# Reordered steps on four engines in the attention of two layers, with each group of the first half begun by its shortest query tile

**Profile.** The page is one execution under the profiler, slowest core; times in us unless marked ns, Lnnn a source line. Parts: engine busy times, 40 slices in busy tenths (PEclk is TensorE's granted clock), DMA queues, the critical chain, the costliest instruction groups (busy, mean ns, idle before and its releaser), DMA issues.

```text
span 2186.8 us, 33083 instructions
## 1 busy us (share of the span) xinstructions
PE 2127.4 (97%) x12329; PEld 1793.0 (82%) x12329; DVE 1438.2 (66%) x2224; ACT 940.0 (43%) x1875; POOL 1292.3 (59%) x752
## 2 busy tenths in 40 slices
PE   6999999999999999999999999999999999999997
PEld 4788888787899988897667898888897677888886
DVE  6834877654666592874637677677955627777676
ACT  3254663112556510544744555412555725455312
POOL 5756404766477687853556545577663657444675
PEclk9999999999999999999999999999999999999998
DMA  8322103422133233231102222322220112223221
GB/s 320 153 85 97 57 23 114 175 79 94 60 115 110 104 140 135 97 116 40 40 20 80 94 113 80 116 97 88 101 88 33 40 39 97 97 78 116 97 97 58
DMA packets 32777, 206.79 MB, mean 95 GB/s; under 512 B 4080, under 2 KB 4336, under 8 KB 11632
## 3 DMA queue, kind: packets, MB, share of 16 engines
q1 hardware_dynamic: 32192, 200.27, 25.0%
q10 hardware_dynamic: 432, 4.46, 0.5%
HBM read 202.61 MB, written 2.10 MB: 94 GB/s over the span
## 4 chain that ended last, share of the span: by engine, by line
PE 84%; issue 5%; DVE 4%; POOL 3%; ACT 1%; DVEq 1%; POOLq 1%; DMA 0%; ACTq 0%; SPq 0%
PE PS L1300 18%; PE PS L1302 17%; PE PS L1301 17%; PE PS L1555 3%; PE PS L1557 3%; PE PS L1556 3%; PE PS L1631 2%; PE PS L1632 2%; PE PS L1633 2%; PE PS L1779 2%; PE PS L1791 2%; PE PS L1430 2%; PE PS L1432 2%; PE PS L1433 2%; PE PS L1805 1%
## 5 line engine op out<-in xcount | busy, mean ns | idle before, releaser
L1000 POOL TENSOR_TENSOR w_hi<-raw,zero_c 128x512 fp32r<-128x512 f32 (+1 forms) x131 | 267.2, 2058 | 316.1 <-PE PS L1302 314.8
L1004 POOL TENSOR_TENSOR w_lo<-raw,w_hi 128x512 fp32r<-128x512 f32 (+1 forms) x131 | 346.8, 2667 | 5.5
L1300 PE MATMUL PS<-b_hi,w_hi 128*128 128x512 f32 x512 | 203.1, 397 | 0.9 <-POOL w_lo L1279 0.9
L1301 PE MATMUL PS<-b_lo,w_hi 128*128 128x512 f32 x512 | 203.0, 396 | 0.0
L1302 PE MATMUL PS<-b_hi,w_lo 128*128 128x512 f32 x512 | 203.0, 396 | 0.0
L3627 DVE TENSOR_TENSOR b_lo<-a_all,b_hi 128x512 fp32r<-128x512 f32 x44 | 162.5, 3733 | 49.2 <-ACT b_hi L2746 49.2
L1300 PE MATMUL PS<-f_hi,w_hi 128*128 128x512 f32 x448 | 177.6, 396 | 0.7 <-DVE f_lo L2928 0.7
L1302 PE MATMUL PS<-f_hi,w_lo 128*128 128x512 f32 x448 | 177.7, 397 | 0.0
L1301 PE MATMUL PS<-f_lo,w_hi 128*128 128x512 f32 x448 | 177.6, 396 | 0.0
L1023 POOL TENSOR_TENSOR w_lo<-raw,w_hi 128x512 fp32r<-128x512 f32 x48 | 70.9, 1477 | 92.6 <-ACT w_hi L2738 92.6
L1147 POOL TENSOR_TENSOR ring<-ring,stats 128x512 f32<-128x512 f32 (+3 forms) x76 | 53.5, 726 | 109.7 <-DVE stats L3826 109.4
(11 more groups left out here) (594 smaller groups left out, 6835.9 us busy)
## 6 DMA issues: line engine op xcount, KB each, us to landing
raw<-slabs_dram SPq DMA_DIRECT2D x161, 1024.0 KB, 4.8
aux<-ada_dram SPq DMA_DIRECT2D x18, 512.0 KB, 5.6
ada_first<-ada_dram SPq DMA_DIRECT2D x11, 512.0 KB, 14.3
cmpw<-cmpw_dram ACTq DMA_DIRECT2D x2, 2048.0 KB, 11.6
ada_late<-ada_dram SPq DMA_DIRECT2D x8, 512.0 KB, 3.3
ada_last<-ada_dram SPq DMA_DIRECT2D x8, 512.0 KB, 6.1
xT<-xT_dram SPq DMA_DIRECT2D x1, 2048.0 KB, 9.3
out_dram<-t SPq DMA_DIRECT2D x4, 512.0 KB, 3.2
```

The lines of the kernel that those rows point to most:

```text
L1000: high = nc.gpsimd.tensor_tensor(w_hi[:, slot, c], raw[:, slot, c], zero[:, 0:c.stop - c.start], ALU.add)
L1004: low = nc.gpsimd.tensor_tensor(w_lo[:, slot, c], raw[:, slot, c], w_hi[:, slot, c].bitcast(f32), ALU.subtract)
L1300: nc.tensor.matmul(out, a_hi_, b_hi_, start=start, stop=False)
L1301: nc.tensor.matmul(out, a_hi_, b_lo_, start=False, stop=False)
```

**Old kernel.**

- three runs, median (lowest to highest): 2186.47 us (2185.44 to 2186.73)
- the profiled execution, its time: 2188.54 us
- its span, first to last instruction: 2186.8 us
- mean granted TensorE clock: 0.993
- busy: PE, PEld, DVE, ACT, POOL: 2127.4, 1793.0, 1438.2, 940.0, 1292.3 us
- attention of layer 0, from the first score to the first output product: 1022.97 to 1116.08 us
- attention of layer 1, the same: 1664.97 to 1759.05 us

**Task.**

```python
for layer in range(2):
    h = rms_norm_2(x, g_mix[layer])
    qkv = h @ w_in[layer]                                # 1024 x 3072
    qa, ka, va, qb, kb, vb, qc, kc, vc = split(qkv)      # 4, 4 and 8 heads of 64
    o_a = differential_attention(qa, ka, va, positions, lam, g_diff[layer], lam_init)
    o_b = moba_attention(qb, kb, vb, positions)
    o_c = dilated_attention(qc, kc, vc, positions)
    x = x + concatenate([o_a, o_b, o_c], -1) @ w_out[layer]
    x = x + conv_gated_mlp(rms_norm_2(x, g_ffn[layer]), w_up[layer], ...)

def differential_attention(...):       # per head two maps of 32 dimensions
    p = softmax(causal(q @ k.T * scale))
    a = p[:, :, 0] - lam * p[:, :, 1]
    o = rms_norm_2(a @ v, g_head) * (1 - lam_init)
```

**Patch.** Five edits. The tiles of the first half come in the order j = 0, 3, 1, 2. On VectorE the reciprocal of a pair stands ahead of the masks of the same step, and what `finish_group` does comes one step later (LAG_OUT 8), which also moves DIFF_AT; the DIFF numbers are set so that the square, the gain and the out unit stay at steps 35, 36 and 42, and the sum, the root and the scale go to 38, 39 and 40 (37, 38 and 39 before). On ScalarE a turn's or the out unit's copies stand ahead of the step's `copy`. On GpSimd chunk 1 of the input projection has M4's low part ahead of the first release.

```diff
-        LAG_T, LAG_V, LAG_OUT = 4, 6, 7
+        LAG_T, LAG_V, LAG_OUT = 4, 6, 8
...
-                for n, j in enumerate((3, 0, 2, 1)):
+                for n, j in enumerate((0, 3, 1, 2)):
...
-        DIFF_SQ, DIFF_SUM, DIFF_GAIN, DIFF_ROOT, DIFF_SCALE, DIFF_TURN = (DIFF_AT + n for n in (1, 3, 2, 4, 5, 8))
+        DIFF_SQ, DIFF_SUM, DIFF_GAIN, DIFF_ROOT, DIFF_SCALE, DIFF_TURN = (DIFF_AT + n for n in (0, 3, 1, 4, 5, 7))
...
                     low(n, "M1").then_inc(op_pool_low, 1)
                     low(n, "M2").then_inc(op_pool_low, 1)
-                    if n > 0:
+                    if n > 1:
                         release(n)
...
                     low(n, "M4").then_inc(op_pool_low, 1)
-                    if n == 0:
+                    if n <= 1:
                         release(n)
                     release(n)
                     low(n, "M7").then_inc(op_pool_low, 1)
...
                 for t in range(len(plan.units) + LAG_V):
-                    u = plan.at(t - LAG_T)
+                    u = plan.at(t)
+                    if u is not None and not u.jobs:
+                        front(u)
+                    before = plan.at(t - LAG_T)
+                    if before is not None and before.jobs:
+                        copy(before)
                     if u is not None and u.jobs:
-                        copy(u)
-                    u = plan.at(t)
-                    if u is not None:
                         front(u)
...
                 for t in range(len(plan.units) + LAG_OUT):
+                    ready = plan.at(t - 2)
+                    if ready is not None and ready.kind == "pair":
+                        weigh(ready)
                     u = plan.at(t)
                     if u is not None:
                         front(u)
...
-                    u = plan.at(t - 2)
-                    if u is not None and u.jobs:
-                        weigh(u)
+                    if ready is not None and ready.kind == "diff":
+                        weigh(ready)
```

**Predicted.** TensorE is busy 97% of the span, so only its idle time and lower-clock time can go. Gains of 3.2 + 2.0 + 3.5 + 4.4 - 1.6 = 11.5 us gave a median of 2175.0 us, range 2167 to 2183.

**Effect.** Run time went down by 0.50%.

The changed kernel took 2176.56 us (median of five runs, 2173.09 to 2177.32) beside 2186.73 us of the kernel before: a ratio of 0.9950, 95% interval 0.9938 to 0.9962, so 10.2 us faster. The prediction was 2175.0 us, in a range from 2167 to 2183. A second set of six runs of the same kernel, taken with the last experiments, had a median of 2172.99 us beside 2186.79 (0.9942, 0.9927 to 0.9957). The profiled execution took 2176.61 us, 11.9 less than that of before. VectorE's and ScalarE's lines behind the edits have moved by two to four: L3817 is now L3819, L3840 is L3842.

The account below looks back on a forecast made before the run.

Parts of the forecast that it names:

- part 2: Attention's first half: shorter first wait, held clock and fewer late combines, gaining 3.5 us in layer 0, 4.4 in layer 1.
- Part 1, layer 0: Input projection, chunk 1: M4's low part ahead of the release cuts M4's wait to 0 to 0.6 us, gain 3.2.
- Layer 1: Same input projection edit: M4 no longer waits, M5 waits 3.1 us for VectorE, clock loss 2.0; gain 2.0 us.
- the first half begins with 128 keys: Attention's start: a 128-key first tile shortens the first pair's chain, so the first turn waits for nothing; 2.2 us per layer.
- Part 3: Attention's second half: copy waits go, but the out unit waits 2.0 us for GpSimd, clock costs 1.4; 0.8 us slower per layer.
- VectorE blocked by the reciprocal: Rival: the reciprocal ahead of the masks waits for ScalarE's exponential and delays TensorE's scores; 2194 us, chance 0.15.
- Input gain lost: Rival: in the input projection M5 waits with clock loss in both layers, 5.2 us go; 2180.2 us, chance 0.13.
- First wait moved: Rival: the attention's first wait moves to unit 3, now 512 wide, giving back 2.2 us per layer; 2179.4 us, chance 0.07.
- All waits go: Rival: GpSimd's chain is shorter than reckoned, so the out unit does not wait; 2168 us, chance 0.13.

Follow-up runs that it names:

- the split rotation: Changed kernel, in layer 1 only, with half of chunk 0's rotation behind M5's low part; 2173.21 us beside 2184.83, ratio 0.9947.
- the old tiles: Changed kernel with the first half's tiles in the order 3, 0, 2, 1 again; 2174.67 us beside 2186.65, ratio 0.9946.
- part 1 alone: Kernel before with only M4's low part of chunk 1 put ahead of GpSimd's first release; 2181.11 us beside 2186.65, ratio 0.9977.
- the early scale: Changed kernel with GpSimd's scale of `O2` ahead of unit 38's scaling instead of behind it; 2170.68 us beside 2186.65, ratio 0.9932.
- the reciprocal alone: Kernel before with only the pairs' reciprocals put ahead of the masks of their step; 2181.02 us beside 2185.99, ratio 0.9977.
- the kernel with neither edit: Changed kernel with the reciprocal behind the masks and tiles in order 3, 0, 2, 1 again; 2181.64 us beside 2184.83, ratio 0.9984.

**Why the prediction was right, and where it was not.**

The time was right, and most terms stand, but one step of part 2 named the wrong edit, and its error changes which edit to keep. That the sum came out so well is in part luck: the first halves gained 2.3 us more than was predicted, the second halves lost 2.6 more, and only some 1.3 us of each is the same work counted on the other side of the boundary.

**Part 1, layer 0:** predicted a gain of 3.2 us with M4 waiting 0 to 0.6; measured 3.4, with a wait of 0.34. GpSimd's four instructions took 7.06 us in one piece and ended at 938.02, within the 937.7 to 938.7 of the prediction (also where 0.4 us is added, by which TensorE ended M2 earlier in this trace). **Layer 1:** predicted 2.0, measured 2.6. M5's wait is 2.74 us, not 3.1, and the clock behind it cost 1.4 us (15 matmuls at 0.21 us from start to start instead of 0.12), not 2.0. M5's low part ended 29.6 us behind the first matmul of chunk 0's M1 before (1580.77 less 1551.13) and 31.65 after (1577.87 less 1546.22), so the two moved GpSimd instructions held VectorE up by 2.0 us; the row of the rotation gave 2.2. The Trainium skill, "SBUF — State Buffer", section "SBUF: two separate sides", describes a lock held for whole instructions, which would have made it up to 2.5. The direction is as the section says; the 2.5 us, the prediction's estimate by that rule, are more than the 2.0 measured here. That VectorE's lateness in the rotation was the cause of M5's wait is shown by the split rotation.

**Part 2:** the sums came out (predicted 3.5 and 4.4 us, measured 4.6 and 5.6, of which 0.6 to 0.7 is work that only moved across the boundary). The step that failed is "the first half begins with 128 keys ... gain 2.2 us per layer". The first turn did come to wait for nothing, but the reciprocal ahead of the masks does that without the short tile: 0.45 us of wait at full clock with the old tiles. With the reciprocal behind, the short tile does help, by 1.2 to 1.3 us per layer over both halves (92.65 against 91.46 us where the clock held at the out unit, 94.26 against 92.97 where it fell). With it ahead, the order of the tiles is worth nothing that these runs can tell (88.21 against 88.06 us, 2170.68 against 2170.79). The prediction's chain after the change has no masks ahead of the reciprocal, so this edit is in it, but the whole gain was put down to the short tile, and the reciprocal was counted for the later combines only. It had the 0.4 to 1.2 us earlier start of GpSimd in its own text, and did not set it against the first wait of 1.8 us. The 1.4 us of clock per layer were not certain either: behind the same wait of 1.80 us the clock held in layer 1 of the run with part 1 alone. The new waits were there: unit 15's values 1.15 us (0.7 predicted), unit 0's masks 0.84 (1.0 predicted).

**Part 3:** a wait of 2.0 us at the out unit was predicted, 1.87 measured, for the reason given, as the early scale shows. The clock's 1.4 us was 1.6 or nothing, by the execution. The term of 0.8 us slower per layer was 2.1 in the profiled execution, just outside its bound of 2.0, and 0.5 where the clock held; without the clock it was expected to be 0.6 us faster, and the missing 1.1 us are mostly the 0.7 us of work that the tiles moved here.

**The rivals:** VectorE blocked by the reciprocal is refuted. In 1019 to 1112 us VectorE's waits for exponentials were few:

```profile
DVE ring L3819 <- ACT ring L2864: 2.1, 3, 1.6
...
DVE stats L3828 <- ACT ring L2864: 1.7, 2, 1.4
DVE ring L3819 <- ACT T L2864: 0.8, 1, 0.8
```

That is 4.6 us over a layer's 24 pairs, and TensorE waited for masks once, 0.84 us; the rival needed 0.24 us per pair on TensorE's side. "Input gain lost" is refuted by part 1 alone. "First wait moved" did not come: the only wait near there is 0.64 us for unit 2's combine (L3842). "All waits go" did not come by itself. One moved scaling brings it near.

Over the whole, part 1 alone gained 5.5 us and the reciprocal alone 5.0. Their sum of 10.5 us is the change's whole gain in the first set of runs (10.2) and most of it in the second (13.8); the two were not run together, so that they add is argued and not shown. In the traces the attention of both layers took 187.2 us before (185.8 with part 1 alone, where the clock held in layer 1's first half), 179.1 with the reciprocal alone, and 181.1 and 177.9 in the changed kernel's two profiles. So beside the reciprocal the change's other edits in the attention (the tiles, the lag of 8, ScalarE's order and the DIFF steps) cost 2.1 us together or gave 1.2, by whether the clock fell behind the out unit's wait. None of the last three was taken back alone. A combine's wait of 1.06 us per layer, still there with the reciprocal alone, is absent in the changed kernel with the old tiles (first half 52.84 against 51.62 us), which the lag would explain; the out unit's wait, which the kernel with the reciprocal alone does not have, takes it back.

What stays open is why the clock fell behind the out unit's wait, and behind the first pair's, in one execution and not in another.

**What to carry to other kernels.**

When a change holds two edits that attack the same wait, work out for each alone what it takes off, since the first may leave the second nothing. Lay a boundary between two stretches so that the same work is counted on both sides of it, or compare the sum of both. Where an in-order engine makes an operand for a late consumer, look at what stands just ahead of it: one scaling of 1.61 us cost 0.8 us per layer here, 2.4 where the clock fell behind the wait, and moving it by one place was free. Before moving an instruction of VectorE, look at what GpSimd does at its new time: the division a step earlier put a combine beside GpSimd's splitting, and TensorE waited 1.00 us for it.

**What the runs showed of the hardware that was not expected.**

Behind a wait of one length the granted clock may fall or hold. Behind the out unit's 1.87 us it fell in both layers of the first profile (0.96 over the second half) and held in both of the second (1.00); in the kernel with neither edit it fell in layer 0 (39.99 us) and held in layer 1 (38.41 us) behind waits of 1.88 and 1.87 us. Over all traces of this study it fell behind nine of the out unit's thirteen waits of 1.84 to 1.88 us, and held behind four. Behind the first pair's 1.8 us it fell in both layers of the kernel before and of the run with neither edit and in layer 0 of the run with part 1 alone (0.97 over the first half), and held in layer 1 of that run (1.00, 55.31 us instead of 56.60). The price was about 1.6 us each time that it fell at the out unit, and 1.3 us at that first pair. The out unit's waits of 0.74 to 1.10 us were all followed by full clock, so a shorter wait bought more than its own length where the clock would have fallen.
